# A two-layer streaming encoder on one core: operands of 64 partitions for the 64 sample tokens become operands of 128

## What was changed

The operands of 64 partitions get all 128:

- The sample's two transposes take all 128 rows of the probabilities tile and the full identity. The first turns columns 0 to 127, the second columns 64 to 191. Each gives 128x128 values, of which the first 64 columns are the sample's; the rows beyond 64 hold what the tile held before and land in columns that nothing reads.
- The results stand at columns 0 and 128 of the bank, so ACT takes both in one instruction, and DVE too (`sample_probs`).
- The new keys' value tile is used with all 128 rows. Its lower 64 rows are zero, as `VF` was cleared.
- `token_rows` takes 128 rows of `RS` (ones below) against 64 columns of the identity.
- The selection masks take 128 rows of `SEL`; so POOL clears the sample's part of it, and DVE (before writing it) and PE (before reading it) wait for that.
- The small turns of the latents and index keys take 128 rows, and give 128 columns in place of 64 and 72.

```diff
+        def sample_probs(turned):
+            return turned[:, 0:2 * P].rearrange("p (j q) -> p j q", q=P)[:, :, 0:DEC]
...
-                    ins = pe.matmul(place(t), RS[0:r, column, t:t + 1].to_broadcast([r, P]), IDN[0:r, 0:r],
+                    ins = pe.matmul(place(t), RS[:, column, t:t + 1].to_broadcast([P, P]), IDN[:, 0:r],
                                     start=True, stop=True)
...
-                    pe.transpose(out[0:r, KLT * P:KLT * P + ROPE], BO[0:ROPE, 0, t * P:t * P + r],
-                                 IDN[0:ROPE, 0:ROPE]).then_inc(t_done, 1)
+                    pe.transpose(out[0:r, KLT * P:(KLT + 1) * P], BO[:, 0, t * P:t * P + r], IDN[:, :]).then_inc(t_done, 1)
...
-                            masks = [(slice(0, DEC), IDB[0:r, 0:r], SEL[0:r, first + PAST:first + n]),
-                                    (slice(DEC, w), IDB[0:r, 0:r], SEL[0:r, first:first + PAST])]
+                            if h == 16:
+                                pe.wait_ge(setup_c, 9)
+                            masks = [(slice(0, DEC), IDB[:, 0:r], SEL[:, first + PAST:first + n]),
+                                    (slice(DEC, w), IDB[:, 0:r], SEL[:, first:first + PAST])]
...
-                    pe.transpose(out[0:DEC, 0:DEC], p[0:DEC, 0:DEC], IDN[0:DEC, 0:DEC])
-                    ins = pe.transpose(out[:, DEC:2 * DEC], p[0:DEC, DEC:DEC + PAST], IDN[0:DEC, 0:DEC])
+                    for j in range(2):
+                        ins = pe.transpose(out[:, j * P:(j + 1) * P], p[:, j * DEC:j * DEC + P], IDN[:, :])
...
-                sources = ((slice(0, DEC), TOK_TILES - 1), (slice(0, P), TOK_TILES))
-                for j, (rows, tile) in enumerate(sources):
-                    pe.matmul(out[:, SEQ:NT + DEC], Vh[rows, tile, :], PS[rows, j, :, :].rearrange("p a q -> p (a q)"),
+                for j, tile in enumerate((TOK_TILES - 1, TOK_TILES)):
+                    pe.matmul(out[:, SEQ:NT + DEC], Vh[:, tile, :], PS[:, j, :, :].rearrange("p a q -> p (a q)"),
                               start=(j == 0), stop=False, skip_group_check=True)
-                    ins = pe.matmul(out[:, SEQ:NT], Vl[rows, tile, :], PS[rows, j, 0, :], start=False, stop=(j == 1),
+                    ins = pe.matmul(out[:, SEQ:NT], Vl[:, tile, :], PS[:, j, 0, :], start=False, stop=(j == 1),
                                     skip_group_check=True)
...
-                r, n = rows_of(t), IDX_DIM + HEADS
-                pe.transpose(out[0:r, 0:n], YK[0:n, t * P:t * P + r], IDN[0:n, 0:n]).then_inc(t_done, 1)
+                r = rows_of(t)
+                pe.transpose(out[0:r, 0:P], YK[:, t * P:t * P + r], IDN[:, :]).then_inc(t_done, 1)
...
-                    act.activation(PS[0:DEC, 0, 0, :], out[0:DEC, 0:DEC], ACT.Copy)
-                    act.activation(PS[:, 1, 0, :], out[:, DEC:2 * DEC], ACT.Copy).then_inc(pt_hi, 1)
+                    act.activation(PS[:, :, 0, :], sample_probs(out), ACT.Copy).then_inc(pt_hi, 1)
...
-                    dve.tensor_tensor(PS[0:DEC, 0, 1, :], out[0:DEC, 0:DEC], PS[0:DEC, 0, 0, :].bitcast(F32), ALU.subtract)
-                    dve.tensor_tensor(PS[:, 1, 1, :], out[:, DEC:2 * DEC], PS[:, 1, 0, :].bitcast(F32), ALU.subtract).then_inc(t_free, 1)
+                    dve.tensor_tensor(PS[:, :, 1, :], sample_probs(out), PS[:, :, 0, :].bitcast(F32), ALU.subtract).then_inc(t_free, 1)
...
                     dve.wait_ge(chain, taken[t])
+                    if t == QT:
+                        dve.wait_ge(setup_c, 9)
...
             pool.memset(VF[:, :, :], 0.0).then_inc(setup_c, 1)
+            first, n = sel_cols(QT)
+            pool.memset(SEL[:, first:first + n], 0.0).then_inc(setup_c, 1)
```

## What the kernel has to compute

```
logits = q @ k.T * scale + bias          (masked by chunk; in layer 1 also by the selection)
p      = softmax(logits)
out    = p @ v
```

## Where the time went without the edit

| | |
|---|---|
| Time, median of 3 runs | 1700.84 us (1700.33 to 1701.52) |
| Profiled execution, span (no time but its span is given) | 1704.1 us, 31787 instructions |
| PE busy | 1669.8 us, 98% of the span |
| PEld, DVE, ACT, POOL busy | 1609.4, 1106.1, 806.5, 576.5 us |
| HBM read and written | 86 GB/s over the span |

### Its profile

How to read it: one execution, slowest core, us unless ns; L and a number is a source line. 1 busy time by engine, 2 the same in 40 slices (tenths; PEclk the granted TensorE clock), 3 DMA queues, 4 the chain that set the end, 5 groups by cost and what they waited for, 6 DMA issues and landing times.

```text
span 1704.1 us, 31787 instructions
## 1 busy us (share of the span) xinstructions
PE 1669.8 (98%) x12338; PEld 1609.4 (94%) x12346; DVE 1106.1 (65%) x2085; ACT 806.5 (47%) x1528; POOL 576.5 (34%) x431
## 2 busy tenths in 40 slices
PE   7999999999999999999999999999999999999998
PEld 6989999999998999999999999899988999999998
DVE  4566655655556797488477679634357965884776
ACT  4365545454546565155235345544356541552443
POOL 4354345354533123012112347554450220220122
PEclk9999999999999999999999999999999999999999
DMA  5322132232232133233323142333231241333231
GB/s 153 107 55 57 53 87 83 74 97 74 86 100 67 51 87 112 62 100 104 96 75 88 50 112 68 88 109 112 62 109 53 82 120 50 100 112 88 75 93 63
DMA packets 253560, 145.45 MB, mean 85 GB/s; under 512 B 21934, under 2 KB 243820, under 8 KB 253412
## 3 DMA queue, kind: packets, MB, share of 16 engines
q1 hardware_dynamic: 248952, 136.26, 27.9%
q0 software_dynamic: 3616, 6.92, 1.5%
q10 hardware_dynamic: 844, 0.24, 0.1%
HBM read 130.69 MB, written 15.32 MB: 86 GB/s over the span
## 4 chain that ended last, share of the span: by engine, by line
PE 83%; DVE 10%; ACT 3%; issue 2%; DMA 1%; POOL 1%; SPq 0%; DVEq 0%; ACTq 0%
PE ACC L1261 40%; PE ACC L1687 7%; PE ACC L1689 7%; PE ACC L1688 7%; PE T L1261 3%; PE S L1261 2%; PE ACC L1551 2%; PE S L1526 2%; DVE SCO L2877 1%; DVE TOP L2874 1%; PE S L1689 1%; PE S L1687 1%; PE S L1688 1%; PE T L1539 1%; ACT PR L2118 1%
## 5 line engine op out<-in xcount | busy, mean ns | idle before, releaser
L3358 POOL TENSOR_TENSOR WL<-RAW,WH 128x1024 fp32r<-128x1024 f32 (+3 forms) x84 | 181.1, 2159 | 160.4 <-ACT WH L1994 160.2
L3513 POOL TENSOR_TENSOR HF<-SG,U 128x576 f32<-128x576 f32 x44 | 65.1, 1479 | 497.7 <-ACT SG L2316 402.0
L1261 PE MATMUL ACC<-XGh,WH 128*128 128x288 f32 (+1 forms) x1008 | 229.7, 309 | 2.9 <-DVE YQ L2730 1.3
L1261 PE MATMUL ACC<-XGh,WL 128*128 128x288 f32 (+1 forms) x1008 | 217.2, 297 | 0.0
L1261 PE MATMUL ACC<-XGl,WH 128*128 128x288 f32 (+1 forms) x1008 | 216.8, 297 | 0.0
L1994 ACT ACTIVATE WH<-RAW 128x1024 fp32r<-128x1024 f32 (+3 forms) x159 | 153.2, 971 | 78.9 <-PE ACC L1261 43.4
L1687 PE MATMUL ACC<-TB,WH 128*128 128x288 f32 x640 | 189.1, 295 | 0.6
L1689 PE MATMUL ACC<-TB,WL 128*128 128x288 f32 x640 | 188.7, 295 | 0.0
L1688 PE MATMUL ACC<-TB,WH 128*128 128x288 f32 x640 | 188.5, 294 | 0.0
L1261 PE MATMUL ACC<-HH,WH 128*128 128x288 f32 x1032 | 179.2, 295 | 0.0
L1261 PEld LDWEIGHTS ACC<-XGh,WH 128*128 128x128 f32 (+1 forms) x1008 | 160.8, 190 | 9.2 <-DVE YQ L2730 2.2
(11 more groups left out here) (477 smaller groups left out, 4339.6 us busy)
## 6 DMA issues: line engine op xcount, KB each, us to landing
RAW<-in_w_gate_dram SPq DMA_DIRECT2D x44, 512.0 KB, 3.8
RAW<-in_w_up_dram SPq DMA_DIRECT2D x44, 512.0 KB, 4.4
RAW<-in_w_down_dram SPq DMA_DIRECT2D x32, 512.0 KB, 4.1
RAW<-in_w_in_even_dram SPq DMA_DIRECT2D x29, 512.0 KB, 5.0
RAW<-in_w_in_odd_dram SPq DMA_DIRECT2D x28, 512.0 KB, 4.2
RAW<-in_w_out_even_dram SPq DMA_DIRECT2D x16, 512.0 KB, 4.3
RAW<-in_w_down_dram SPq DMA_DIRECT2D x16, 384.0 KB, 3.4
RAW<-in_w_out_odd_dram SPq DMA_DIRECT2D x8, 512.0 KB, 4.9
```

Of the source, the lines that this page charges most:

```text
L1261: ins = pe.matmul(out[0:m, 512 * b:512 * b + width], left, right[:, b * width:(b + 1) * width], start=(first and part == 0), stop=(last an ...
L3358: pool.tensor_tensor(WL[slot][:, 0:n], RAW[slot][:, 0:n], WH[slot][:, 0:n].bitcast(F32), ALU.subtract).then_inc(w_lo_pool, 1)
L3513: pool.tensor_tensor(HF[:, q, :], SG[:, q, :], U[:, q, :], ALU.mult).then_inc(h_out, 1)
```

## Forecast, written ahead of the run

PE's own stream was taken as the bound, with empty stretches at changes between 64 and 128 rows. Five terms summed to 19.6 us; 91%, 17.8 us, off the 1700.84 us median gave 1683.0 us, range 1680.5 to 1690.5.

## Timing with the edit

The edit saved 0.8% of the run time.

| | before | changed |
|---|---|---|
| Median | 1700.59 us (4 runs) | 1687.48 us (4 runs, 1687.28 to 1687.83) |
| Ratio, 95% interval | | 0.992, 0.9906 to 0.9933 |
| Span of the profiled execution | 1704.1 us | 1685.5 us |

The kernel became 13.1 us faster, 0.8%. The forecast was 1683.0 us, in a range of 1680.5 to 1690.5, with 0.93 on faster. The two spans differ by 18.6 us, and that is not the effect. Line L1277 (L1280 in the changed kernel) turns up first in the first norm, and everything ahead of that is start-up, which the change does not touch. Line view of each kernel, the matmuls of this line into S: shortest, median and longest in ns, first and last start in us.

The account below looks back on a forecast made before the run.

Parts of the forecast that it names:

- What bounds the kernel: PE's stream bounds it nearly everywhere, busy 1669.8 of 1704.1 us; changes between 64 and 128 rows leave the array empty.
- turned probabilities: The sample's two transposes in each head: 0.43 us becomes 0.22, saving 0.21 us 24 times, 5.0 us.
- weighted values: Loads from the new keys' value products to the next line: 0.82 us becomes 0.55, saving 0.27 us 24 times, 6.5 us.
- rows of roots: Calls of ten matmuls in `token_rows`: 1.45 us becomes 1.10, saving 0.35 us in each of 14 calls, 4.9 us.
- masks: The sample's selection masks between two score products: 0.43 us becomes 0.18, saving 0.25 us 8 times, 2.0 us.
- small turns: Latents' turns with their neighbours: 0.58 us becomes 0.33, saving 5 x 0.25 = 1.2 us; nothing counted for the index keys.
- it does not do what it says: Wider forms still switch something, for instance with 64 columns, so savings and losses cancel: 1700.8 us; chance 0.04.
- The share that arrives: Part of PE's 19.6 us saving that shortens the kernel: 91%, 17.8 us, between PE's chain share of 83% and all.
- late next: Next thing PE would wait for: ACT's and DVE's probabilities at L1539, 1.3 us of waits, expected to grow by tenths.
- Eaten by the consumers: PE runs ahead and waits for DVE and ACT; half the sum gained, 9.8 us: 1691.0 us; chance 0.10.
- The drain stays and the overlap is lost: Empty stretches belong to starting new kinds of work, not rows; turns cost 4.1 us more: 1704.9 us; chance 0.03.
- More than the sum: Merged instructions and earlier buffers also remove a tenth of PE's remaining waits; 22 us gained: 1678.8 us; chance 0.03.

## Afterwards

### Why the prediction was right, and where it was off

**What bounds the kernel** was right: PE's own stream, and in it not the busy time but the distances. The quantity named, the empty stretch at each change between 64 and 128 rows, is shown by the run with the other order, which added such changes to the same matmuls and lost 6.6 us in the stretch. The gain was overestimated all the same: 17.8 us were forecast and 13.1 came, within the range.

**The terms**, all measured as ends or load starts in PE's stream, summed over every place:

| part | predicted us | measured in the stream |
|---|---|---|
| turned probabilities | 5.0 | 4.1 |
| weighted values | 6.5 | 6.1 |
| rows of roots | 4.9 | 4.1 |
| masks | 2.0 | 0.0 |
| small turns | 1.2 | 1.1 |
| sum | 19.6 | 15.3 |
| arrives | 17.8 | 12.4 in the stretch, 13.1 in the medians |

- *Turned probabilities:* the size for each, 0.21 us, is exact at 18 of 24 heads. I had multiplied by 24. At the others, in the first and last heads of a layer above all, PE stands before or behind the turns and waits for probabilities or operands, so the drain was hidden already. I had named this, but put it into the allowance instead of the term.
- *Weighted values:* 0.25 us at each of 24. The error is that of rows rounded to 0.01 us.
- *Rows of roots:* 0.33 us at ten calls, 0.19 at the four second calls of a pair of diff heads, where PE waits for DVE's BO: that wait's growth of 0.5 us is already taken off the 4.1.
- *Masks:* **the step that failed.** I took it from the products with 128*64 that 64 columns cost nothing. That holds for float32r, and for float32 transposes, as the latents' last turn in the changed kernel shows. It does not hold for bfloat16. The masks of the prompt tiles, also bfloat16 but with 128 columns, would have been the fair comparison for the columns, and the rival "it does not do what it says" was true of this one part.
- *Small turns:* right in the stream; 0.8 of 1.1 us went into the waits for CKF.
- *The share that arrives:* 91% was taken, 12.4 of 15.3 is 81%. What was named as late next was ACT's probabilities at L1539, and these grew by 0.3 us only. Larger were ACT's U at the start of both SwiGLU blocks (0.8, half of it just behind the stretch's end) and DVE's CKF (0.7 in two waits by the rows, 0.8 by the starts behind them). Each stands directly behind a place where PE saved time. Some 1.3 us more are spread over places of at most 0.16 us each. PE's share of the chain, 83%, which I had as the lower end, comes closer, 15.3 x 0.83 = 12.7, but nothing here shows that this is more than chance.

**The rivals.** *Eaten by the consumers* was true for a fifth, not for half. *The drain stays and the overlap is lost* is refuted by the turns' 0.22 us. *More than the sum* did not happen: DVE and ACT were not what kept PE waiting in most heads. POOL's clearing took 0.26 us and nobody waited for it.

**The baseline.** The execution profiled before had a start-up 6.3 us longer than the one after. I worked from the median, which was right. From the span the forecast would have been 3.3 us higher, for a reason that the page does not show and the timelines do: 5.4 of the 6.3 us are PE's lower pace until 30.3 us in place of 15.8. It would have come nearer to the measured time, by luck.

### What to carry to other kernels

In a stream of full-size matmuls, look at the distances of weight loads, not at PE's busy time: a step of 0.2 us and more in place of 0.11 at an operand of 64 rows is an empty array, and it is paid on the way in and on the way out; a bfloat16 operand of 64 columns cost about as much here. Compare kernels from a point behind the start-up. If the missing rows can be had as zeros for nothing, pad the operand (96 and 128 rows did equally well); if not, put the small operands side by side so that the array changes once. Of what that saves, expect to lose a part at the next place where PE waits for another engine, and look for that place directly behind the edit.

### What the runs showed of the hardware that was not expected

- 96 rows behave as 128: steps of 0.11 us, against 0.22 to 0.27 us into and out of 64 rows.
- For columns it depends on the operation: 64 columns in float32r (0.09 us a step) and in float32 transposes cost nothing extra; in bfloat16 the two masks cost 0.24 us more than with 128 columns (0.43 against 0.19 us between the products), and in float32 sums the steps changed from 0.15, 0.06 and 0.33 us to 0.11, 0.11 and 0.24.
- Two changes of rows cost 0.27 us and four cost 0.55 us: the price adds up evenly.
- PE's lower pace at the start lasted until 30.3 us in one execution and until 15.8 us in another, with PE busy throughout from about 12 us; the profiled executions of this study reach their first norm up to 7 us apart, mostly through this.
